# Column-group matmuls with the sums turned back: adaLN front and later sums, mLSTM denominators and router logits

## What was changed

The partition sums are done in four column groups: a stationary of 32 columns makes TensorE fill 32 partitions of the result, and four such matmuls fill one bank with four groups of outputs as rows. ScalarE (and in the front also VectorE) copies the bank to SBUF, TensorE turns it back by transposes, and VectorE reads the wanted columns. In the front, VectorE's eight multiply-adds are gone: TensorE multiplies each arriving block of `w_ada` by the broadcast column of `c` and accumulates over the eight blocks, with four matmuls of 128 columns of the identity between later blocks. The table of the relative bias is done earlier, and the first unit's HI half goes ahead of the scaled rows and its second half between them. Sums 1, 3, 4, 5 and 6 take the group form; sum 2 keeps the old one. The mLSTM denominators become 8 group matmuls and 2 transposes for each layer, the router logits 8 group matmuls (256 columns each), a copy, two transposes and one more reduction on VectorE.

```diff
         if i == CH["mf"][0]:
             s.wait_ge(*mem_out.all())
...
+    def split_hi_half(a, part):
+        n = cursor["hi"]
+        i, h = halved[n], size(halved[n]) // 2
+        if part == 0:
+            a.wait_ge(*raw[slot_of[i]](i))
+            if n >= NH:
+                a.wait_ge(*used(halved[n - NH]))
+        z = a.activation(HI[:, n % NH, h * part:h * part + h], raw_at(i)[:, h * part:h * part + h], ACT.Copy)
+        if part:
+            z.then_inc(*hi.up(i))
+            cursor["hi"] += 1
+        else:
+            z.then_inc(*act_fm.up("halfhi", i))
...
-    def act_fm_biased(a, tag, banks, func, scale, bias, cols=XF):
+    def act_fm_biased(a, tag, banks, func, scale, bias, cols=XF, amid=None):
         for cp in range(4):
+            if cp == 2 and amid:
+                amid()
...
-            s.wait_ge(*dve_ada("step", prev))
+            s.wait_ge(*(pe_ada("front", prev) if n == 0 else dve_ada("step", prev)))
...
-                    v.wait_ge(*pe_ada("sum", SAME_SUM[n]))
+                    v.wait_ge(*pe_ada("turned", SAME_SUM[n]))
...
+    FCOL = ar(2304, 512)
+
+    def pe_front_step(t, m):
+        _, parts, sl, slot, _, _ = ADA[m]
+        t.wait_ge(*ada_in[sl](m))
+        if m == 0:
+            t.wait_ge(*dve_front("c"))
+        for half, bank in ((0, 7), (1, 3)):
+            for j in range(4):
+                z = t.matmul(PS[32 * j:32 * j + 32, bank, 0:256], view(PC[:, m:m + 1], [0, 32]),
+                             slot[:, 512 * j + 256 * half:512 * j + 256 * half + 256], start=(m == 0), stop=(m == 7))
+        z.then_inc(*pe_ada.up("front", m))
+
+    def pe_front_turn(t):
+        t.wait_ge(*act_front("fcol"))
+        t.wait_ge(*dve_front("fcol"))
+        turn(t, [(PS[:, 7, 128 * n:128 * n + 128], FCOL[:, 128 * n:128 * n + 128]) for n in range(4)]).then_inc(
+            *pe_ada.up("fturned"))
+
+    def act_front_columns(a):
+        a.wait_ge(*pe_ada("front", 7))
+        a.activation(FCOL[:, 0:256], PS[:, 7, 0:256], ACT.Copy).then_inc(*act_front.up("fcol"))
+
+    def dve_front_columns(v):
+        v.wait_ge(*pe_ada("front", 7))
+        v.tensor_copy(FCOL[:, 256:512], PS[:, 3, 0:256]).then_inc(*dve_front.up("fcol"))
+
+    def dve_front_sum(v):
+        v.wait_ge(*pe_ada("fturned"))
+        v.tensor_tensor(MOD[:, 0, 0:16].rearrange("p (j n) -> p j n", j=4), view(PS[:, 7, 0:1], [32, 4], [128, 4]),
+                        pcols("b_ada0", 16).rearrange("p (j n) -> p j n", j=4), ALU.add).then_inc(*dve_ada.up())
+        v.wait_ge(*dve_ada.last())
+        v.tensor_scalar(MOD[:, 0, 8:16], MOD[:, 0, 8:16], 1.0, None, ALU.add).then_inc(*dve_ada.up("mod", 0))
+
+    def pe_ada_sum(t, n, bank):
 
         t.wait_ge(*dve_ada("step", ADA_OF[n]))
         for j in range(ADA_SUM[n][2]):
-            z = t.matmul(PS[:, bank, at + j:at + j + 128], SUMMED[n][:, 128 * j:128 * j + 128], ones, start=True, stop=True)
+            z = t.matmul(PS[:, bank, j:j + 128], SUMMED[n][:, 128 * j:128 * j + 128], ones, start=True, stop=True)
         z.then_inc(*pe_ada.up("sum", n))
 
-    def dve_ada_sum(v, n, bank, at=0):
+    def pe_ada_groups(t, n, bank):
+        w = 32 * ADA_SUM[n][2]
+        t.wait_ge(*dve_ada("step", ADA_OF[n]))
+        for j in range(4):
+            z = t.matmul(PS[32 * j:32 * j + 32, bank, 0:w], ones[:, 0:32], SUMMED[n][:, w * j:w * j + w], start=True,
+                         stop=True)
+        z.then_inc(*pe_ada.up("sum", n))
+
+    def act_ada_groups(a, n, bank):
+        w = 32 * ADA_SUM[n][2]
+        a.wait_ge(*pe_ada("sum", n))
+        a.activation(SUMMED[n][:, 0:w], PS[:, bank, 0:w], ACT.Copy).then_inc(*act_res.up("adacols", n))
+
+    def pe_ada_turn(t, n, bank):
+        t.wait_ge(*act_res("adacols", n))
+        turn(t, [(PS[:, bank, 128 * b:128 * b + 128], SUMMED[n][:, 128 * b:128 * b + 128])
+                 for b in range(ADA_SUM[n][2] // 4)]).then_inc(*pe_ada.up("turned", n))
+
+    def dve_ada_sum(v, n, bank):
         l, q0, r = ADA_SUM[n]
-        v.wait_ge(*pe_ada("sum", n))
-        z = v.tensor_tensor(MOD[:, l, q0:q0 + r], PS[:, bank, at:at + r], pcols(f"b_ada{l}", r, q0), ALU.add)
+        if n in (0, 2):
+            v.wait_ge(*pe_ada("sum", n))
+            z = v.tensor_tensor(MOD[:, l, q0:q0 + r], PS[:, bank, 0:r], pcols(f"b_ada{l}", r, q0), ALU.add)
+        else:
+            v.wait_ge(*pe_ada("turned", n))
+            z = v.tensor_tensor(MOD[:, l, q0:q0 + r].rearrange("p (j b) -> p j b", j=4),
+                                view(PS[:, bank, 0:1], [32, 4], [128, r // 4]),
+                                pcols(f"b_ada{l}", r, q0).rearrange("p (j b) -> p j b", j=4), ALU.add)
...
-        for m, n in ((5, 6), (6, 5)):
-            t.wait_ge(*dve_ada("step", m))
-            for _ in range(n):
-                t.matmul(PS[:, 3, 0:128], ident, ident, start=True, stop=True)
+        pe_front_step(t, 0)
+        t.wait_ge(*par0.all())
+        turn(t, [(PS[:, 0, 0:128], PR[:, 0, :])]).then_inc(*pe_front.up("param", 0))
+        pe_front_step(t, 1)
+        pe_front_step(t, 2)
+        t.wait_ge(*dve_front("posrow"))
+        t.matmul(PS[:, 2, 0:80], ONER, SROW, start=True, stop=True)
+        for k in range(2):
+            z = t.matmul(PS[:, 2, 128 + k:129 + k], POSF[:, 128 * k:128 * k + 128], ONER[:, 0:1], start=True, stop=True)
+        z.then_inc(*pe_front.up("small"))
+        pe_front_step(t, 3)
+        t.wait_ge(*par.all())
+        turn(t, [(PS[:, 1, 0:late_at - 128], PR[0:late_at - 128, 1, :])]).then_inc(*pe_front.up("param", 1))
+        t.wait_ge(*act_front("bias", 1))
+        for m in range(4, 8):
+            pe_front_step(t, m)
+            for _ in range(4 if m < 7 else 0):
+                t.matmul(PS[:, 5, 0:128], ident, ident, start=True, stop=True)
+        pe_front_turn(t)
         t.wait_ge(*one_in.all())
-        pe_ada_sum(t, 0, 7)
...
         a.activation(alog, alog, ACT.Exp).then_inc(*act_front.up("alog"))
         a.wait_ge(*pe_front("param", 1))
         a.activation(PC[:, 128:late_at], PS[:, 1, 0:late_at - 128], ACT.Copy).then_inc(*act_front.up("param", 1))
-        for h in range(4):
-            a.wait_ge(*pe_front("bias", h))
-            a.activation(RB[:, h, :], PS[:, 4 + h % 3, 0:384], ACT.Copy).then_inc(*act_front.up("bias", h))
+        act_front_columns(a)
         split_hi(a)
-        split_hi(a)
+        split_hi_half(a, 0)
...
-        for m in range(8):
-            ada_step(v, m)
-            if m == 2:
-                v.wait_ge(*small.all())
-                v.tensor_copy(POSF, POSI).then_inc(*dve_front.up("posrow"))
-        split_lo(v)
+        v.wait_ge(*small.all())
+        v.tensor_copy(POSF, POSI).then_inc(*dve_front.up("posrow"))
+        dve_front_columns(v)
+        split_lo(v)
+        v.wait_ge(*act_front("param", 0))
+        dve_front_sum(v)
         split_lo_half(v, 0)
-        v.wait_ge(*act_front("param", 0))
-        dve_ada_sum(v, 0, 7)
...
-        ret_scores(2, 3)
         if l == 0:
             t.wait_ge(*dve_mix("lg", l, 1))
-            pe_ada_sum(t, 1, 3)
+            pe_ada_groups(t, 1, 3)
+        ret_scores(2, 3)
         turn_probs(0)
+        if l == 0:
+            pe_ada_turn(t, 1, 3)
         turn_probs(1)
...
-            act_fm_biased(a, ("h", 0), FIRST_BANKS, ACT.Identity, lambda c: modc(0, 1, c), lambda c: modc(0, 0, c))
+            act_fm_biased(a, ("h", 0), FIRST_BANKS, ACT.Identity, lambda c: modc(0, 1, c), lambda c: modc(0, 0, c),
+                          amid=lambda: split_hi_half(a, 1))
...
+        if l == 0:
+            act_ada_groups(a, 1, 3)
...
         def done(n, p):
-            if n in (9, 18, 30):
-                t.wait_ge(*act_ffn("ffn", "silu", p - 1))
-                pe_ada_sum(t, 2 + n // 9, 2 * ((p + 1) % 2))
+            if n in (9, 18):
+                t.wait_ge(*dve_ffn("ffn", "hid", p - 1))
+                pe_ada_groups(t, 2 + n // 9, 2 * ((p + 1) % 2) + 1)
+            if n in (10, 19):
+                pe_ada_turn(t, 2 + n // 9, 2 * ((p + 1) % 2) + 1)
+            if n == 29:
+                t.wait_ge(*dve_ffn("ffn", "hid", p - 1))
+                pe_ada_groups(t, 5, 2)
+                pe_ada_groups(t, 6, 3)
             if n == 30:
-                pe_ada_sum(t, 6, 2 * ((p + 1) % 2), 16)
+                pe_ada_turn(t, 6, 3)
+                pe_ada_turn(t, 5, 2)
...
-        pe_ffn(t, "ffn", ("f", 0), lambda p: act_ffn("ffn", "silu", p) if p not in (2, 5) else dve_ada("mod", 3 + p // 3),
-               lambda p: dve_ffn("ffn", "hid", p), done, before_end, True)
+        pe_ffn(t, "ffn", ("f", 0), lambda p: act_ffn("ffn", "silu", p),
+               lambda p: dve_ffn("ffn", "hid", p) if p not in (2, 5) else dve_ada("mod", 3 + p // 3), done, before_end, True)
...
+            if p in (3, 6):
+                act_ada_groups(a, 2 + p // 3, 2 * ((p + 1) % 2) + 1)
+            if p == 10:
+                act_ada_groups(a, 6, 3)
+                act_ada_groups(a, 5, 2)
...
-            if n in (9, 18):
```

(69 more changed lines are left out.)

## The computation

```python
for layer in range(DEPTH):
    mod = c @ w_ada[layer] + b_ada[layer]                 # c is 1 x 1024, w_ada[layer] 1024 x 6144
    sh_a, sc_a, g_a, sh_f, sc_f, g_f = [m[:, None, :] for m in jnp.split(mod, 6, -1)]
    h = x * (1.0 + sc_a) + sh_a
    u = h @ w_in[layer]
    ...
    x = _layer_norm(DEEPNORM_ALPHA * x + (1.0 + g_a) * mix, ln_g[layer, 0], ln_b[layer, 0])
    h = x * (1.0 + sc_f) + sh_f
    ...
# router, 8 experts
logits = (t @ w_router).astype(jnp.float32) + b_router
top_v, top_i = lax.top_k(logits, TOP_K)
# mLSTM
den = jnp.sum(s, axis=-1) + w_inter * jnp.einsum("bhld,bhd->bhl", q_, n)
h = num / jnp.maximum(jnp.abs(den), jnp.exp(-m_row))[..., None]
```

## Where the time went without the edit

| what | value |
| --- | --- |
| time, median of 3 runs | 2598.14 us (2596.49 to 2598.47) |
| the profiled execution: time, span | 2595.11 us, 2593.3 us |
| TensorE busy (matmul) | 2543.2 us, 98% |
| VectorE busy | 2158.1 us, 83% |
| ScalarE busy | 1524.7 us, 59% |
| DMA | 685.62 MB, mean 264 GB/s |
| granted TensorE clock, mean | 0.998 |
| chain that ended last | TensorE 84%, VectorE 11%, DMA 2%, ScalarE 1% |

### Profiler output for the unedited kernel

How to read it: one execution, slowest core, us unless ns; L and a number is a source line. 1 busy time by engine, 2 the same in 40 slices (tenths; PEclk the granted TensorE clock), 3 DMA queues, 4 the chain that set the end, 5 groups by cost and what they waited for, 6 DMA issues and landing times.

```text
span 2593.3 us, 37210 instructions
## 1 busy us (share of the span) xinstructions
PE 2543.2 (98%) x15367; PEld 2264.9 (87%) x15367; DVE 2158.1 (83%) x2430; ACT 1524.7 (59%) x1580; POOL 74.1 (3%) x111
## 2 busy tenths in 40 slices
PE   7999999999999999999999999999999999999998
PEld 6889989878888888888888899999999999998998
DVE  6988878799889989888989989975577799854877
ACT  3533345667777777777777666544554566444544
POOL 1010000100000000000001000000000000000000
PEclk9999999999999999999999999999999999999999
DMA  9669966399999999999999954443655543554553
GB/s 332 228 241 368 363 236 207 106 368 394 394 392 393 384 385 387 382 382 379 368 365 390 337 188 150 158 171 123 211 185 190 183 132 124 176 182 143 179 190 111
DMA packets 380223, 685.62 MB, mean 264 GB/s; under 512 B 27722, under 2 KB 200528, under 8 KB 375120
## 3 DMA queue, kind: packets, MB, share of 16 engines
q1 hardware_dynamic: 358624, 662.02, 71.1%
q10 hardware_dynamic: 19135, 10.14, 1.3%
q0 software_dynamic: 2288, 11.01, 1.1%
HBM read 672.63 MB, written 14.16 MB: 265 GB/s over the span
## 4 chain that ended last, share of the span: by engine, by line
PE 84%; DVE 11%; DMA 2%; ACT 1%; issue 1%; POOL 0%; SPq 0%; POOLq 0%; DVEq 0%; ACTq 0%
PE PS L467 25%; PE PS L469 24%; PE PS L468 24%; DVE AR L3150 3%; PE PS L575 3%; DVE LO L462 2%; PE PS L2830 2%; PE PS L1762 2%; DMA RAW<-in_w_ada_dram 1%; DMA AR<-in_w_ada_dram 1%; PE PS L785 1%; ACT HI L441 1%; DMA RAW<-in_w_in_dram 1%; PE PS L2894 1%; PE PS L2873 1%
## 5 line engine op out<-in xcount | busy, mean ns | idle before, releaser
L462 DVE TENSOR_TENSOR LO<-RAW,HI 128x2048 fp32r<-128x2048 f32 (+1 forms) x407 | 921.9, 2272 | 150.4 <-ACT HI L441 149.4
L441 ACT ACTIVATE HI<-RAW 128x2048 fp32r<-128x2048 f32 x410 | 780.6, 1905 | 332.1 <-PE PS L469 288.4
L467 PE MATMUL PS<-X1H,HI 128*128 128x256 f32 (+1 forms) x2128 | 607.7, 286 | 5.8 <-DVE X1L L659 4.7
L468 PE MATMUL PS<-X1L,HI 128*128 128x256 f32 (+1 forms) x2128 | 603.3, 284 | 0.0
L469 PE MATMUL PS<-X1H,LO 128*128 128x256 f32 (+1 forms) x2128 | 603.2, 283 | 0.0
L467 PE MATMUL PS<-HI,X1H 128*128 128x512 f32 x1056 | 418.4, 396 | 4.0 <-DVE LO L462 3.6
L467 PEld LDWEIGHTS PS<-X1H,HI 128*128 128x128 f32 (+1 forms) x2128 | 407.6, 192 | 11.4 <-issue 6.5
L469 PE MATMUL PS<-HI,X1L 128*128 128x512 f32 x1056 | 412.1, 390 | 0.0
L468 PE MATMUL PS<-LO,X1H 128*128 128x512 f32 x1056 | 411.4, 390 | 0.0
L468 PEld LDWEIGHTS PS<-X1L,HI 128*128 128x128 f32 (+1 forms) x2128 | 407.7, 192 | 1.6
L469 PEld LDWEIGHTS PS<-X1H,LO 128*128 128x128 f32 (+1 forms) x2128 | 407.7, 192 | 0.5
(11 more groups left out here) (434 smaller groups left out, 2689.9 us busy)
## 6 DMA issues: line engine op xcount, KB each, us to landing
RAW<-in_w_in_dram SPq DMA_DIRECT2D x66, 1024.0 KB, 5.4
RAW<-in_expert_w_gate_dram SPq DMA_DIRECT2D x66, 1024.0 KB, 7.8
RAW<-in_expert_w_up_dram SPq DMA_DIRECT2D x65, 1024.0 KB, 8.4
RAW<-in_expert_w_down_dram SPq DMA_DIRECT2D x61, 1024.0 KB, 7.7
RAW<-in_ffn_w_up_dram SPq DMA_DIRECT2D x55, 1024.0 KB, 5.7
AR<-in_expert_w_down_dram SPq DMA_DIRECT2D x51, 1024.0 KB, 8.2
AR<-in_expert_w_up_dram SPq DMA_DIRECT2D x47, 1024.0 KB, 8.0
AR<-in_expert_w_gate_dram SPq DMA_DIRECT2D x46, 1024.0 KB, 7.8
```

Source lines behind the costliest of these rows:

```text
L441: a.activation(HI[:, n % NH, 0:size(i)], raw_at(i), ACT.Copy).then_inc(*hi.up(i))
L462: v.tensor_tensor(LO[:, m % NH, 0:n], raw_at(i), HI[:, m % NH, 0:n].bitcast(F32), ALU.subtract).then_inc(*lo.up(i))
L467: t.matmul(o, lh, rh, start=first, stop=False)
L468: t.matmul(o, lh, rl, start=False, stop=False)
```

## Expected

The prediction took TensorE, busy for all 125 us, to bound the feed-forward stage, and VectorE the mixer. Its gains, 4.7 + 0.9 + 3.0 + 1.3 + 1.1 = 11.0 us, gave 2587 us, range 2581 to 2595.

## On the chip

The edit cost 0.87% of the run time.

| what | before | after |
| --- | --- | --- |
| time, median of 4 runs | 2598.3 us (2596.49 to 2599.59) | 2620.99 us (2618.84 to 2622.7) |
| ratio | | 1.0087, 95% interval 1.007 to 1.0105 |
| profiled execution: time, span | 2595.11, 2593.3 us | 2622.7, 2620.9 us |
| TensorE busy | 2543.2 us, 98% | 2552.1 us, 97% |
| VectorE busy | 2158.1 us | 2140.7 us |

The change makes the kernel 22.7 us slower by the medians. The two profiled executions are 27.6 us apart: the one of before took 2595.11 us, a little less than its four timed runs, and the one of after is the longest of its four.

What follows compares the result with a forecast made beforehand.

Steps and rivals of the forecast that it cites:

- 4.7 us for the four sums there: Feed-forward stage: sums 3, 4 and 5 save 1.8 us each, sum 6 0.9, 6.2 us in all; 4.7 taken for DMA.
- the loads no longer waiting for VectorE: Front: claimed as the source of most of the 1.1 us gained there.
- a gain of 1.1 us in the front: Front: 3.7 us at the last block not all won, since the rows of x land late; 1.1 us counted.
- The cost of the matmuls themselves: TensorE: 0.134 us a record of 512 columns in groups, 0.117 a transpose record; 2.0 us a sum instead of 3.8.
- The router and denominator terms (1.3 and 3.0 us): Router: logits fall from 3.7 to 1.6 us, gain 1.3; denominators: 2.8 to about 1.3 a layer, 3.0 for two.
- The path to the other side: Handoffs to ScalarE and back stop TensorE 2 to 3 us at eight places, loads keeping pace: about 2604 us; slower 0.04.
- the share of sum 1: First mixer: sum 1 saves 1.8 us of TensorE, but VectorE is busy 59.9 of 65 us, so 0.9 counted.

## Looking back

### Why the prediction was wrong

The forecast was 2587 us, 11 us faster, in a range of 2581 to 2595; the kernel took 2620.99, 22.7 us slower. "Lag" is how much later a mark of the trace comes than in the one trace of the kernel before.

**The main cause: two hand-offs in the feed-forward stage.** The prediction argued that this stage is all TensorE (125 of 125 us busy in the profile before), so that whatever TensorE saves there is gained. It counted 4.7 us for the four sums there and nothing for the hand-offs. That step failed. 125 of 125 us says that the other engines kept ahead of TensorE with the hand-offs they had, not that they would with more; and the change put two new ones into their queues: TensorE's turn waits for a copy that stood third in ScalarE's queue (3.1 us, twice), and TensorE's next unit waits for `mod`, whose write stood in VectorE's queue behind a LO half that itself depends on the unit TensorE had just finished (4.8 us, twice). That is 15.6 us of idle time, and behind each wait TensorE ran at a granted clock of 0.50 for 3 to 6 us. Between the end of the first mixer and the start of layer 1 the changed kernel loses 19.8 us in the profile. Moving just these two short instructions forward in their queues, with every matmul and turn kept, took the kernel from 2620.99 to 2602.1 us (from 1.0087 to 1.0018 of the kernel before); the write of `mod` alone gave 15.4 us, the copy alone 10.6. The 4.7 us became 1.6 us in the trace of that kernel, in which two waits of 1.5 us for `mod` are left.

**The clock.** The prediction priced every matmul at the full clock and had no term for the clock. With the waits removed and the group matmuls kept, the mean over 200 to 325 us is 0.99 instead of 0.93. Over the traces of the change and its variants the clock fell behind each of the six waits of 4.8 us and behind five of the six of 3.1 us; behind the router's wait of 2.1 us it fell in five traces of seven. The Trainium skill, TensorE: Matmul & The Clock Gate, Part 1 (What's actually happening), says that "the default state is throttled, and activity releases the throttle". The feed-forward stage agrees, with 0.50 behind the waits of 4.8 us and 1.00 where TensorE is never idle.

**The front.** The prediction saw correctly that the rows of x, queued behind the blocks of `w_ada`, keep the front from gaining much. It then took for granted that blocks would be consumed as they land, "the loads no longer waiting for VectorE". They waited for TensorE instead, which did the relative-bias table first: 7.4 us of waiting for its constants and 5.5 us of matmuls, with step 0 at 15.8 instead of 6.5 us, so that the first slot came free 10 us late, the rows of x behind the blocks were issued 6.7 us late, and the first scaled rows were written 7.1 us late. With the table spread between the steps (and four matmuls of the identity left out), the lag there was 1.9 us and the kernel took 2615.7 us, 5.3 less, or 4.4 by the ratios. The forecast of a gain of 1.1 us in the front had the wrong sign; the queue ahead of the new work was not read.

**The cost of the matmuls themselves was right.** A record of 512 columns in four groups takes 0.134 us, a front step 1.07 us from 21 us on, as forecast for the last of them, and the denominators bring 1.7 to 1.8 us a layer where 1.5 were forecast. In four groups a record of 256 float32 columns takes 0.067 us, against 0.225 us for one with 128 stationary columns (57.6 us for 256 records), 3.4 times less. The Trainium skill, TensorE: Matmul & The Clock Gate (Why this matters for your kernels), gives 2.38 times for three small matmuls put in distinct column groups. The trace agrees in kind, with one group more.

**The router and denominator terms (1.3 and 3.0 us) were for the most part TensorE time that didn't set the end.** With these two parts alone on the old kernel the time was 2598.71 against 2597.66 us, ratio 1.0003 (0.9994 to 1.0012), so 4.3 us are excluded and 1.6 us are not. VectorE reads the logits only behind a LO half of 2.3 us that it does either way, so TensorE waits 2.1 us for the picks where it waited 0.5, and the clock falls to 0.66 behind that. The first layer's 1.7 us and 1.0 us more were given back within 190 us, 2.0 us of it in new waits for VectorE; the second layer's 1.8 us stayed but for 0.3.

**What is left.** With the table and both instructions moved, the kernel took 2597.0 us against 2597.66, ratio 1.0001 (0.9992 to 1.001). The loss is gone with these three moves, and of the 11 us of forecast gain no more than about 2 can be there. In that trace the lag is -1.5 us at the start of layer 1, +0.4 where the experts begin and +1.8 at their end. The step to +0.4 goes with the low clock behind the router's wait (0.64 from 520 to 524 us). The second, over experts that no version changed, stands in all seven changed traces (1.4 to 2.3 us) and may belong to the one trace of before: the kernel before itself took 2594.43 to 2603.29 us from one execution to the next, with a mean clock of 0.998 or 0.997 in those under 2597 us and of 0.994 or 0.995 in those over 2600.

**The path to the other side** that the prediction named, engines' hand-offs stopping TensorE for 2 to 3 us at each of eight places, at 2604 us, was the right mechanism with a chance of 0.04. It happened at four places in the feed-forward stage, for 3.1 and 4.8 us, with the clock behind them, which that path didn't name; and the loads didn't keep their pace (332 instead of 365 GB/s).

**Left open.** Early in the experts the clock falls in all seven changed traces (0.57 with router and denominators alone) and not in the one trace of before (1.00), with idle time of about 2.9 us in both; whether other executions of the kernel before have it too isn't known, and so neither is the small gain or loss that is left. Nor is the share of sum 1 in the 1.3 to 3.2 us by which the first mixer became shorter, nor why the front's steps take 1.9 us before 27 us when the clock column reads 1.00.

### What to carry to other kernels

Before counting a saving on a busy engine as time, read the queues that the new version leans on: for each new hand-off, list what stands ahead of it in the other engine's queue and whether any of that waits, through a ring of buffers, for the engine that is going to wait. Put the short instruction that releases the busy engine ahead of the long one of the stream. When work is moved to another engine, compare the time at which its first piece starts with the time at which the old engine started it, since the slots that it frees set when the loads run. And hold a lag of 1 or 2 us against more than one trace of the kernel before, since the clock behind a short wait differs from one execution to the next.

### What the runs showed of the hardware

- A wait of 3 to 5 us on TensorE cost about 1.6 times its length here: without the two of 4.8 us the kernel took 15.4 us less, without the two of 3.1 us 10.6 us less. Behind the four of them in the change's trace TensorE ran for 6.0, 5.9, 3.2 and 5.9 us at the lower clock (0.50).
- The lower clock didn't come behind every wait: it came behind all six of 4.8 us, five of six of 3.1 us, and in five of seven traces behind the same wait of 2.1 us.
- Eight float32 matmuls of 32 stationary and 256 moving columns, two in each of four column groups (16 records), take 1.07 us, and 1.94 us before 27 us in the same trace, where the clock column reads 1.00.
